# Attention between the pieces of the input projection: order q, k, v, gate, u, with layer 0's projection in plain fp32

## The chip, the cores and the metric

One core of one Trainium2 chip runs the whole program. The metric is the device time of one execution in microseconds. TensorE is written PE, VectorE DVE, ScalarE ACT, GpSimd POOL, and SyncE SP; in this program SP only starts DMA transfers.

## The reference

A trunk of two layers on 256 tokens of width 1024, all in fp32. In each layer:

```python
mod = silu(c) @ w_ada[l] + b_ada[l]                  # adaLN: sh1, sc1, g1, sh2, sc2, g2, each 1024 wide
h = rmsnorm(x, norm1_g[l]) * (1 + sc1) + sh1
z = h @ w_in[l]                                      # 1024 -> 2560: u, v (gate), q, k, v, each 512
out_a = gelu(u) * (tril(w_s) @ (rms(gelu(v)) * vnorm_g) + b_s)   # gMLP: 8 groups, chunks of 128 tokens
a = softmax(q1 @ k1.T) - lam * softmax(q2 @ k2.T)                # 4 heads, two causal maps each, per head
out_b = rms(a @ v_b) * subln_g * (1 - lam_init)
x = x + g1 * (concat(out_a, out_b) @ w_out[l])
h = rmsnorm(x, norm2_g[l]) * (1 + sc2) + sh2
x = x + g2 * (swiglu(h) if l == 0 else top2_of_8_experts(h))
```

and a last rmsnorm. The five 512-column blocks of z are numbered 0 to 4 in the order u, v (below: the gate block), q, k, v.

## The kernel before

**Weights.** All weights come from HBM in chunks of 1 MB, in the order of chunk_stream(), through a ring of 11 buffers (raw); SP starts chunk n when chunk n-11 has been used up (a wait on split_done). A matmul weight is used as a sum of two fp32r numbers: ACT copies a half chunk, rounded, to w_hi (split_hi, L734), DVE subtracts to get w_lo (split_lo, L1069), and PE makes three fp32r matmuls for one product (three(), L1552 to L1554): hi x hi, lo x hi and hi x lo. The activations are split likewise: hT_hi on ACT (L767), hT_lo on DVE (L1156). w_hi and w_lo have three buffers each, so a split waits until PE has used the one three before it.

**adaLN.** After the first four blocks, the modulation (w_ada) isn't done on PE but on DVE: one multiply-add for each 128 rows of a 512-column block into ada_acc, eight for each block (ada_half, L1121); PE then sums over the partitions with one plain fp32 matmul (ada_sum, L1580), and ACT or, for the scale blocks, DVE writes the result to mod (modulation_out). BESIDE_IN, BESIDE_OUT and BESIDE_FFN say beside which block of the main work each of these (layer, block) runs. The first four are done partly on PE with plain fp32 matmuls (ada_first, L1566 and L1571).

**Input projection.** project() goes over five blocks of z in the order u, gate, q, k, v, each in four pieces (sub); a piece is a quarter of the 1024 rows, for both token tiles, and so 12 fp32r matmuls of 512 columns. There are 20 pieces, called piece 0 to piece 19 here. Each block's two results are moved to z by ACT (z_block, L844), the first two through Gelu. Into the pieces PE puts the transposes of w_s, of q and k (before piece 19), the second half of h's transposes, and the adaLN sums. DVE and ACT go over the same pieces in their own written order. The gate block's statistics lie in the later pieces: squares on GpSimd (L620), sums on DVE (L1240), a root on ACT (L859), a reciprocal on DVE, and two multiplications for each tile on GpSimd (v_scaled, L629 and L632), after which v_done lets PE make the gMLP product (L1702).

**Attention.** It begins after piece 19. For each head: scores (L1682, L1688), row maxima on DVE (head_max, L1259), exponentials on ACT (L880), the two maps combined on DVE (head_maps, L1269 to L1277), three transposes on PE (head_map, L1712), a copy of these to aT on ACT (L887), the product with v (head_values, L1721 to L1723), and its copy and squares on ACT (L892, L897). keep_warm() fills two waits with matmuls on ones (L1587).

**Output projection.** Eight pieces as above (out_piece), the first four from the gMLP half, the last four from the attention half, which is transposed after piece 2. DVE then scales with g1 (scale_updates, y_scaled, L1175) and adds to x. One adaLN block is summed before the last piece.

**After it** come the second norm, the feed-forward of layer 0 (blocks of 256 columns, with an adaLN block beside each of the first nine), and in layer 1 the router and the experts.

Each engine has one queue in the order of the code, and the engines wait for one another on semaphores.

Of the kernel before, what the change touches and what calls it, by code (L numbers as in the profile page):

```python
# [23 lines left out]
P = 128  # L24
# [44 lines left out]
BESIDE_IN = [[(0, 4), (0, 5), (0, 6), (0, 7), (0, 8)], [None, (1, 7), (1, 8), (1, 9), (1, 10)]]  # L69
BESIDE_OUT = [(0, 9), (1, 11)]  # L70
BESIDE_FFN = [(0, 10), (0, 11), (1, 0), (1, 1), (1, 2), (1, 3), (1, 4), (1, 5), (1, 6), None, None, None]
# [8 lines left out]
def chunk_stream():  # L80

    s = [("ada", 0, j, half) for j in FIRST_ADA for half in range(2)]
    for layer in range(DEPTH):
        for j in range(INW // CB):
            for half in range(2):
                s.append(("in", layer, j, half))
                if BESIDE_IN[layer][j]:
                    s.append(("ada", *BESIDE_IN[layer][j], half))
        s += [("out", layer, 0, 0), ("out", layer, 1, 0)]
        for half in range(2):  # L90
            s += [("ada", *BESIDE_OUT[layer], half), ("out", layer, half, 1)]
# [24 lines left out]
def trunk(nc, t, out):  # L116
# [7 lines left out]

    S_IN = [0, 0]
    S_OUT = [4 * (INW // CB), 0]
# [15 lines left out]
    with ctx:  # L142
# [57 lines left out]
        vgain = sb("vgain", [P, GW], offset=at_ws + NG * P * 2)  # L200
        lam_rows = sb("lam_rows", [P, 4, DEPTH, DH], offset=base + 2 * KT * SEQ * 4 + NT * INW * 4)
# [6 lines left out]
        o = base  # L208
        qT = sb("qT", [P, NH, SEQ], offset=o); o += NH * SEQ * 4
        kT = sb("kT", [P, NH, SEQ], offset=o); o += NH * SEQ * 4  # L210
        prob = sb("prob", [P, 2, 2, 3 * P], offset=o); o += 2 * 2 * 3 * P * 4
        vsq = sb("vsq", [P, GW], offset=o); o += GW * 4
        assert o <= base + 2 * KT * SEQ * 4
# [98 lines left out]

        def score_bank(h, m):

            return bank[2 * ((h + 1) % 2) + m]

        def qk_bank(part, a):

            return bank[(4, 5, 6, 2)[2 * part + a]]

        def tr_bank(i, half, a):

            return bank[2 + a] if half == 0 else bank[(0 if i == 2 else 4) + a]


# [35 lines left out]
        z_out = sem("z_out")  # L361
# [20 lines left out]
        o_out = sem("o_out")  # L382
        lam_step = sem("lam_step")
# [109 lines left out]
        def taken(n, q):  # L493


            return 2 * n + q + 1
# [17 lines left out]
        def _(sp):  # L514
# [6 lines left out]
            for n, c in enumerate(STREAM):  # L521

                if n >= RING:
                    ahead = n + 1 if c[0] == "gate" else n
                    sp.wait_ge(split_done, freed(ahead - RING, STREAM[ahead - RING][0]))
# [40 lines left out]
        def _(pool):  # L566
# [1390 lines left out]
```

## Time and profile before

| | us |
|---|---|
| median of 3 runs | 1340.27 (1338.73 to 1341.51) |
| the profiled execution | 1338.28 |
| its span | 1336.5 |
| busy: PE | 1252.9 |
| busy: DVE | 1098.2 |
| busy: ACT | 836.9 |
| busy: POOL | 76.6 |

The profile is one execution, with the start and duration of each instruction. Times count from the start of the span; the median of the runs is 2 us above the profiled execution. Matmuls are pipelined and the end of each is modelled, so the distance between two starts tells their cost and the duration shown doesn't. A plain fp32 matmul has two records.

### The profile page before, as it was taken

The page shows a single profiled execution, that of the slowest core. Times are in us where ns is not written, and L with a number is a line of the kernel's source. Part 1 is how long each engine was busy: PE and PEld are TensorE (multiplying, and loading weights), DVE is VectorE, ACT ScalarE, POOL GpSimd, SP SyncE. Part 2 cuts the span into 40 slices and gives each one's busy share as a digit, 9 for nine tenths or more (in the row PEclk, how much of TensorE's full clock was granted, in tenths as well). Part 3 has the DMA queues.
Part 4 walks back from the last instruction along what each step waited for, and adds up shares of the span by engine and source line. Part 5 has one row for each costly group of instructions (what it writes and reads, how often), then busy time and mean ns, then how long its engine had stood idle before and what let it go on. Part 6 is the DMA issues. An engine that isn't in the chain of part 4 may idle for free.

```text
span 1336.5 us, 17720 instructions
## 1 busy us (share of the span) xinstructions
PE 1252.9 (94%) x5567; PEld 900.7 (67%) x5567; DVE 1098.2 (82%) x1379; ACT 836.9 (63%) x1186; POOL 76.6 (6%) x87
## 2 busy tenths in 40 slices
PE   5798879999989988899999999999999999999996
PEld 2576657777767766677677677676676676676664
DVE  2997777888557977688888888998988998988896
ACT  3444544444444463677777776777777777777774
POOL 2101020000011102000000000000000000000000
PEclk9899999999989999899999999999999999999999
DMA  9996557889645826599999999999999999999991
GB/s 294 388 387 225 173 176 244 285 283 337 251 157 171 278 88 218 205 360 365 369 357 367 368 361 367 365 365 366 359 367 367 361 366 370 363 368 368 375 368 60
DMA packets 277873, 409.63 MB, mean 306 GB/s; under 512 B 6676, under 2 KB 209436, under 8 KB 277572
## 3 DMA queue, kind: packets, MB, share of 16 engines
q1 hardware_dynamic: 273732, 393.82, 86.1%
q0 software_dynamic: 4096, 15.25, 3.5%
q8 instruction: 24, 0.39, 0.1%
q14 instruction: 21, 0.17, 0.0%
HBM read 401.70 MB, written 7.34 MB: 306 GB/s over the span
## 4 chain that ended last, share of the span: by engine, by line
PE 74%; DVE 12%; ACT 4%; issue 4%; SPq 3%; DMA 2%; POOL 0%; DVEq 0%; ACTq 0%; POOLq 0%
PE bank L1552 23%; PE bank L1553 23%; PE bank L1554 22%; DVE w_lo L1069 3%; DVE ada_acc L1121 2%; SPq L547 2%; ACT w_hi L734 1%; DMA raw<-in_w_ada 1%; SPq L531 1%; PE bank L1580 1%; DMA raw<-in_moe_w_up 1%; DVE more_lo L1069 1%; PE bank L1900 1%; DVE h_tok L1146 1%; DVE hT_lo L1156 1%
## 5 line engine op out<-in xcount | busy, mean ns | idle before, releaser
L1069 DVE TENSOR_TENSOR w_lo<-raw,w_hi 128x1024 fp32r<-128x1024 f32 x386 | 470.2, 1223 | 86.7 <-ACT w_hi L734 83.3
L734 ACT ACTIVATE w_hi<-raw 128x1024 fp32r<-128x1024 f32 x386 | 402.7, 1052 | 120.8 <-PE bank L1554 113.4
L1069 DVE TENSOR_TENSOR more_lo<-raw,more_hi 128x1024 fp32r<-128x1024 f32 x264 | 308.1, 1218 | 2.6 <-ACT more_hi L734 2.5
L734 ACT ACTIVATE more_hi<-raw 128x1024 fp32r<-128x1024 f32 x264 | 260.1, 1047 | 0.1
L1552 PE MATMUL bank<-w_hi,hT_hi 128*128 128x512 f32 x400 | 169.3, 423 | 24.1 <-DVE w_lo L1069 20.7
L1553 PE MATMUL bank<-w_hi,hT_lo 128*128 128x512 f32 x400 | 159.3, 398 | 0.0
L1554 PE MATMUL bank<-w_lo,hT_hi 128*128 128x512 f32 x400 | 159.2, 398 | 0.0
L1552 PE MATMUL bank<-more_hi,hgT_hi 128*96 128x512 f32 x368 | 149.8, 407 | 2.1 <-DVE more_lo L1069 2.1
L1553 PE MATMUL bank<-more_hi,hgT_lo 128*96 128x512 f32 x368 | 145.0, 394 | 0.0
L1554 PE MATMUL bank<-more_lo,hgT_hi 128*96 128x512 f32 x368 | 144.6, 393 | 0.0
L1552 PE MATMUL bank<-w_hi,hgT_hi 128*96 128x512 f32 x336 | 132.6, 395 | 0.0
L1553 PE MATMUL bank<-w_hi,hgT_lo 128*96 128x512 f32 x336 | 132.6, 395 | 0.0
L1121 DVE SCALAR_TENSOR_TENSOR ada_acc<-raw,silu_c,ada_acc 128x512 f32<-128x512 f32 x152 | 120.0, 789 | 14.4 <-DMA raw<-in_w_ada 7.9
L1554 PE MATMUL bank<-w_lo,hgT_hi 128*96 128x512 f32 x336 | 131.8, 392 | 0.0
L1552 PEld LDWEIGHTS bank<-w_hi,hT_hi 128*128 128x128 f32 x400 | 76.0, 190 | 51.1 <-DVE w_lo L1069 15.1
L1007 ACT ACTIVATE m_silu<-bank 96x256 f32<-96x256 f32 x88 | 33.3, 379 | 117.6 <-PE bank L1554 116.7
L1553 PEld LDWEIGHTS bank<-w_hi,hT_lo 128*128 128x128 f32 x400 | 76.0, 190 | 20.3 <-issue 4.1
L1554 PEld LDWEIGHTS bank<-w_lo,hT_hi 128*128 128x128 f32 x400 | 75.9, 190 | 18.6
L1552 PE MATMUL bank<-w_hi,mT_hi 128*96 128x512 f32 x192 | 76.3, 397 | 5.1 <-DVE mT_lo L1471 5.1
L1554 PEld LDWEIGHTS bank<-more_lo,hgT_hi 128*96 128x96 f32 x368 | 59.4, 162 | 25.9
L1553 PE MATMUL bank<-w_hi,mT_lo 128*96 128x512 f32 x192 | 76.2, 397 | 0.0
L1554 PE MATMUL bank<-w_lo,mT_hi 128*96 128x512 f32 x192 | 75.6, 394 | 0.0
(248 smaller groups left out, 1642.3 us busy)
## 6 DMA issues: line engine op xcount, KB each, us to landing
raw<-in_moe_w_gate SPq DMA_DIRECT2D x88, 1024.0 KB, 11.3
raw<-in_moe_w_up SPq DMA_DIRECT2D x88, 1024.0 KB, 13.6
raw<-in_moe_w_down SPq DMA_DIRECT2D x88, 1024.0 KB, 12.2
raw<-in_w_ada SPq DMA_DIRECT2D x48, 1024.0 KB, 11.2
raw<-in_w_in SPq DMA_DIRECT2D x20, 1024.0 KB, 11.6
raw<-in_ffn_w_gate SPq DMA_DIRECT2D x11, 1024.0 KB, 5.5
raw<-in_ffn_w_up SPq DMA_DIRECT2D x11, 1024.0 KB, 8.1
raw<-in_ffn_w_down SPq DMA_DIRECT2D x11, 1024.0 KB, 11.0
```

The source lines that it names most:

```text
L531: sp.dma_start(raw[:, slot, :].rearrange("p (k n) -> p k n", n=src.shape[2]), src)\
L547: sp.dma_start(raw[:, slot, :].rearrange("p (k n) -> p k n", n=src.shape[2]), src)\
L734: act.activation(like(hi_of(s)), src, ACT.Copy).then_inc(hi_done, 1)
L1007: act.activation(m_silu[0:SLOTS, :], bank[4 + b % 2][0:SLOTS, 0:FB], ACT.Silu).then_inc(m_sl, 1)
L1069: dve.tensor_tensor(like(lo_of(s)), src, like(hi_of(s).bitcast(F32)), ALU.subtract).then_inc(split_done, 1)
L1121: ins = dve.scalar_tensor_tensor(out=acc, in0=raw[:, n % RING, CB * q:CB * q + CB], scalar=silu_c[:, k:k + 1], in1=ada_bias[:, i % 2, :] i ...
L1146: dve.scalar_tensor_tensor(out=dst[:, a, cols], in0=x[:, a, cols], scalar=rstd[:, a:a + 1], in1=by, op0=ALU.mult, op1=ALU.mult)\
L1156: dve.tensor_tensor(lo[:, 4 * half:4 * half + 4, P * a:P * a + P], tr_bank(i, half, a)[:, :].rearrange("p (k n) -> p k n", k=4), hi[:, 4 * ...
L1552: pe.matmul(dst, a_hi, b_hi, start=first, stop=False)
L1553: pe.matmul(dst, a_lo, b_hi, start=False, stop=False)
L1554: return pe.matmul(dst, a_hi, b_lo, start=False, stop=last)
L1580: pe.matmul(bank[7][:, :], ones_r[:, :].bitcast(F32), ada_acc[:, i % 2, :], start=True, stop=True)\
```

## The change

The input projection takes its blocks in the order q, k, v, gate, u, in both layers. The parts of attention are written between its pieces, on each engine: q is transposed before piece 5, k before piece 9, scores of heads 0 and 1 before piece 10, and so on to head_map(3) before piece 19; the last head's values come after it. Copies of q and k out of PSUM are on ACT, those of the v and gate blocks on DVE; aT is now copied by DVE (head_turned) and single-buffered in bank 7; the Gelu of the gate block is a second step on ACT (gates_gelu). The squares and roots of both norms, and the u block's Gelu, stand at the end on ACT (roots_and_u). The squares of the gate block go one tile at a time through one buffer (vsq).

In layer 0 the projection is done by one plain fp32 matmul in place of three (direct), from raw and from an unsplit hT, whose halves ACT and DVE copy; there are no weight splits, and SP waits for in0_used instead of split_done for these chunks. The output projection begins with the attention half. BESIDE_IN of layer 1 has three adaLN blocks, (1, 9) to (1, 11), beside q, k and v; (1, 7) and (1, 8) go to the last blocks of the feed-forward; layer 1 has none beside its output projection. Layer 0 has the same adaLN blocks in the same places, but the sums of two of them now come in the output projection, and that of (0, 9) after its last piece. Tensors that lay on hT's place (qT, kT, prob, vsq) lie in mod, z and ada_acc's neighbourhood.

The diff, cut to its core:

```diff
+IN_ORDER = [2, 3, 4, 1, 0]
+Q_AT, K_AT, V_AT, G_AT, U_AT = range(5)
-BESIDE_IN = [[(0, 4), (0, 5), (0, 6), (0, 7), (0, 8)], [None, (1, 7), (1, 8), (1, 9), (1, 10)]]
-BESIDE_OUT = [(0, 9), (1, 11)]
+BESIDE_IN = [[(0, 4), (0, 5), (0, 6), (0, 7), (0, 8)], [(1, 9), (1, 10), (1, 11), None, None]]
+BESIDE_OUT = [(0, 9), None]
...
             def v_squares(layer):
-                pool.wait_ge(z_out, NT * ((INW // CB) * layer + 2))
                 for a in range(NT):
+                    pool.wait_ge(g_gelu, NT * layer + a + 1)
+                    if NT * layer + a:
+                        pool.wait_ge(vstat_done, NT * layer + a)
                     va = z[:, a, GW:2 * GW]
-                    pool.tensor_tensor(z[:, a, 4 * CB:5 * CB], va, va, ALU.mult).then_inc(v_step, 1)
+                    pool.tensor_tensor(vsq[:, :], va, va, ALU.mult).then_inc(v_step, 1)
...
# ACT
                 def exponentials(h):
                     st = hstat[:, h % 2, :]
                     act.wait_ge(negmax, NH * layer + h + 1)
+                    if h >= 2:
+                        act.wait_ge(at_mm, NH * layer + h - 1)
...
+                def roots_and_u():
+
+                    for a in range(NT):
+                        act.wait_ge(o_out, 2 * NH * (layer + 1))
+                        act.wait_ge(at_mm, NH * (layer + 1))
+                        c0 = 2 * GW
+                        act.activation(z[:, a, 3 * CB:4 * CB], z[:, a, c0:c0 + CB], ACT.Square).then_inc(osq_done, 1)
+                    then(act.activation(scratch[:, :], eps_col[:, :], ACT.Sqrt))
+                    act.wait_ge(vstat_done, NT * (layer + 1))
+                    act.activation(gstat[:, 16:32], gstat[:, 0:16], ACT.Sqrt, bias=eps_col[:, 0:1],
+                                   scale=1.0 / GD).then_inc(vstd_done, 1)
...
+                for piece in range(20):
...
+                    if piece in (14, 15):
+                        exponentials(piece - 14)
+                    if piece == 17:
+                        exponentials(2)
+                    if piece == 18:
+                        exponentials(3)
+                        then(act.activation(scratch[:, :], eps_col[:, :], ACT.Gelu_apprx_tanh))
+                    if piece == 19:
+                        gates_gelu()
+                    if layer and piece > 1:
+                        in_hi(layer, piece)
+                    beside(3 * layer, piece)
                 head_out(0)
+                out_hi(0)
                 head_out(1)
+                out_hi(1)
+                head_out(2)
+                head_out(3)
+                roots_and_u()
                 transposed_hi(hT_hi, 3 * layer + 1, 0)
...
# DVE
+            def transposed(i, half):
+
+                dve.wait_ge(tr_mm, 4 * i + 2 * half + 2)
+                dve.tensor_copy(hT[:, 4 * half:4 * half + 4, P:2 * P],
+                                tr_bank(i, half, 1)[:, :].rearrange("p (k n) -> p k n", k=4)).then_inc(tr_lo, 2)
...
+                def head_turned(h):
+
+                    dve.wait_ge(at_mm, NH * layer + h + 1)
+                    if h:
+                        dve.wait_ge(o_mm, NH * layer + h)
+                    dve.tensor_copy(aT[:, :], bank[7][:, 0:3 * P]).then_inc(at_out, 1)
...
+                for piece in range(20):
+                    t, half, q = piece // 4, piece // 2 % 2, piece % 2
+                    if piece % 4 == 0 and t >= 2:
+                        modulation_out(ada_no[0] - (1 if BESIDE_IN[layer][t - 1] else 0))
+                    if piece == 14:
+                        copy_block(V_AT, v_out)
+                    if piece == 18:
+                        copy_block(G_AT, g_out)
+                    if layer and piece > 1:
+                        in_lo(layer, piece)
+                    beside(3 * layer, piece)
+                    if BESIDE_IN[layer][t]:
+                        ada_half(half, (2 * q, 2 * q + 1))
...
+                    if piece == 12:
+                        head_max(0)
+                    if piece == 13:
+                        head_max(1)
+                    if piece == 14:
+                        head_maps(0)
+                    if piece == 15:
+                        head_maps(1)
+                        head_max(2)
+                    if piece == 16:
+                        head_turned(0)
+                    if piece == 17:
+                        head_max(3)
+                    if piece == 18:
+                        head_maps(2)
+                    if piece == 19:
+                        head_maps(3)
+                head_turned(1)
                 out_lo(0)
+                head_turned(2)
                 out_lo(1)
+                head_turned(3)
+                gate_sums()
...
+                dve.wait_ge(vstd_done, layer + 1)
+                dve.reciprocal(gstat[:, 0:16], gstat[:, 16:32]).then_inc(vrstd_done, 1)
...
# PE
+                def direct(t, sub, a, kk):
+
+                    n = WHERE[("in", 0, IN_ORDER[t], sub // 2)]
+                    k = 2 * sub + kk
+                    c0 = CB * (k % 4)
+                    return pe.matmul(in_bank(t, a)[:, :], hT[:, k, P * a:P * a + P], raw[:, n % RING, c0:c0 + CB],
+                                     start=(k == 0), stop=(k == KT - 1))
...
+                    if piece == 10:
+                        pe.wait_ge(qk_out_a, 3 * (layer + 1))
+                        pe.wait_ge(qk_out_v, layer + 1)
+                        scores(0)
+                        scores(1)
+                    if piece == 13:
+                        pe.wait_ge(exp_done, 4 * (NH * layer + 1))
+                        scores(2)
+                    if piece == 14:
+                        head_map(0)
+                    if piece == 15:
+                        pe.wait_ge(exp_done, 4 * (NH * layer + 2))
+                        scores(3)
+                    if piece == 17:
+                        head_values(0)
+                        head_map(1)
+                    if piece == 18:
+                        head_values(1)
+                        head_map(2)
+                    if piece == 19:
+                        head_values(2)
+                        head_map(3)
...
+                head_values(3)
+                pe.wait_ge(v_done, NT * (layer + 1))
                 pe.wait_ge(ws_out, 2 * (layer + 1))
...
+                keep_warm(WARM_HEAD, 3)
+                transposes(tr, 0, lambda a, k: mix_tile(a, k + 4), lambda a: pe.wait_ge(ob_done, NH * (NT * layer + a + 1)))
+                keep_warm(WARM_HEAD, 3)
                 pe.wait_ge(tr_lo, 4 * tr + 2)
                 out_piece(0)
                 out_piece(1)
+                pe.wait_ge(ua_done, 8 * (layer + 1))
+                transposes(tr, 1, lambda a, k: mix_tile(a, k - 4), lambda a: None)
...
                 for piece in range(4, 8):
                     out_piece(piece)
-                    if piece == 6:
-                        ada_sum()
+                if BESIDE_OUT[layer]:
+                    ada_sum()
```

## Rows read from the trace of the kernel before

**Rows 1.** Busy time by stage: us, busy us (records) of each engine, granted clock, DMA share, GB/s

```profile
48.20:115.80 67.60, 65.54 (x281) 51.39 (x282) 60.01 (x71) 32.37 (x41) 9.73 (x7) 0.97 1.06 384
115.80:142.90 27.10, 19.83 (x127) 15.20 (x125) 18.31 (x61) 17.43 (x66) 0.00 (x0) 0.94 0.17 64
142.90:169.70 26.80, 24.89 (x107) 19.35 (x108) 22.61 (x32) 13.02 (x19) 1.30 (x1) 1.00 0.77 252
405.80:471.00 65.20, 63.62 (x280) 49.52 (x280) 54.85 (x62) 30.26 (x38) 9.92 (x7) 1.00 0.73 240
471.00:494.80 23.80, 17.40 (x125) 13.84 (x124) 16.41 (x56) 17.02 (x65) 0.00 (x0) 1.00 0.19 61
494.80:521.50 26.70, 24.77 (x107) 19.27 (x108) 20.04 (x29) 10.88 (x17) 1.29 (x1) 1.00 0.70 225
```

**Rows 2.** The chain of waits: start us, us, what

```profile
170.10 0.69 DVE y_scaled L1175
...
408.92 0.87 PE bank L1601 x8
...
485.34 1.61 ACT prob L880 x8
```

**Rows 3.** Timeline of PE, plain fp32 matmuls of the first adaLN: start us, us, instruction

```profile
30.08 3.74 PE L1566 MATMUL bank<-raw,silu_b 128*128 128x512 f32 x8
33.66 1.02 PE L1571 MATMUL bank<-ada_acc,ones_r 128*128 128x512 f32 x2
```

**Rows 4.** Timeline of PE, fp32r matmuls in layer 0's projection, first and last of 35

```profile
72.61 0.40 PE L1553 MATMUL bank<-w_hi,hT_lo 128*128 128x512 f32 x1
...
80.55 0.40 PE L1554 MATMUL bank<-w_lo,hT_hi 128*128 128x512 f32 x1
```

**Rows 5.** Timeline of PE after two gaps, 384.44 and 479.94

```profile
384.44 0.76 PE L1552 MATMUL bank<-w_hi,fT_hi 128*128 128x512 f32 x1 [3.04 <-DVE w_lo L1069]
...
390.13 0.47 PE L1553 MATMUL bank<-w_hi,fT_lo 128*128 128x512 f32 x1
...
479.94 0.52 PE L1712 MATMUL bank<-ident_r,prob 128*128 128x128 f32 x3 [1.96 <-DVE prob L1277]
480.39 0.93 PE L1682 MATMUL bank<-kT,qT 64*128 64x128 f32 x8
```

**Rows 6.** Timeline of PE, layer 1's attention stage

```profile
471.74 0.93 PE L1682 MATMUL bank<-kT,qT 64*128 64x128 f32 x8 [0.61 <-DVE kT L1250]
...
473.19 0.93 PE L1682 MATMUL bank<-kT,qT 64*128 64x128 f32 x8
...
485.39 0.49 PE L1721 MATMUL bank<-z,aT 128*128 128x128 f32 x2 [0.58 <-ACT aT L887]
```

**Rows 7.** Timeline of DVE in layer 0

```profile
41.86 1.29 DVE L1156 TENSOR_TENSOR hT_lo<-bank,hT_hi 128x512 fp32r<-128x512 f32 x2 [0.16 <-DVE mod L1096]
...
119.00 1.15 DVE L1259 TENSOR_REDUCE hstat<-bank 128x1 f32<-128x128 f32 x4 [0.40 <-PE bank L1688]
...
124.56 0.18 DVE L1269 RECIPROCAL hstat<-hstat 128x4 f32<-128x4 f32 x1 [0.17 <-DVE mod L1096]
...
125.55 0.75 DVE L1277 SCALAR_TENSOR_TENSOR prob<-prob,hstat 128x128 f32<-128x128 f32 x2
```

**Rows 8.** Timeline of ACT, a table load and the root behind it

```profile
101.56 1.28 ACT L859 ACT_TABLE_LOAD   x1
102.86 0.31 ACT L859 ACTIVATE gstat<-gstat,eps_col 128x16 f32<-128x16 f32 x1
```

**Rows 9.** Timeline of GpSimd, first and last of four products in layer 0

```profile
103.82 1.04 POOL L629 TENSOR_TENSOR z<-z,gstat 128x512 f32<-128x512 f32 x1 [24.05 <-DVE gstat L1245]
...
108.30 1.62 POOL L632 TENSOR_TENSOR z<-z,vgain 128x512 f32<-128x512 f32 x1
```

**Rows 10.** The page, costliest groups: line, operation, xcount | busy us, mean ns | idle before

```profile
L1069 DVE TENSOR_TENSOR w_lo<-raw,w_hi 128x1024 fp32r<-128x1024 f32 x386 | 470.2, 1223 | 86.7 <-ACT w_hi L734 83.3
L734 ACT ACTIVATE w_hi<-raw 128x1024 fp32r<-128x1024 f32 x386 | 402.7, 1052 | 120.8 <-PE bank L1554 113.4
```

More of the change, by code:

```diff
@@ L123, in trunk, with direct_no @@
     EWHERE = {c: n for n, c in enumerate(EXPERT)}
+    DIRECT = [c[0] == "in" and c[1] == 0 for c in STREAM]
+    SPLIT_NO = [n - sum(DIRECT[:n]) for n in range(N0 + 1)]
+    def direct_no(n):
+        return sum(DIRECT[:n]) + 1
     S_IN = [0, 0]
-    S_OUT = [4 * (INW // CB), 0]
+    S_OUT = [0, 0]
     S_FFN = S_OUT[0] + 4 * (D // CB)
@@ L920, in _ @@
-                out_hi(0)
-                head_out(3)
-                head_sums(3)
-                act.wait_ge(osq_done, NT * NH * (layer + 1))
-                act.activation(gstat[:, 40:48], gstat[:, 32:40], ACT.Sqrt, bias=eps_col[:, 0:1],
-                               scale=1.0 / DV).then_inc(ostd_done, 1)
-                for piece in range(1, 8):
+                for piece in range(2, 8):
                     out_hi(piece)
@@ L930, in _ @@
                         transposed_hi(hT_hi, 3 * layer + 1, 1)
-                    if piece == 6:
+                        if BESIDE_IN[layer][4]:
+                            modulation_next()
+                    if piece == 6 and BESIDE_OUT[layer]:
                         modulation_next()
@@ L1199, in _ @@
                     norm(0, SC1, SH1, h_tok, range(2))
-            transposed_lo(hT_hi, hT_lo, 0, 0)
+            transposed(0, 0)
             modulation_out()
@@ L1652, in _, with turned @@
+            def turned(layer, part):
+                for a in range(NT):
+                    for h in range(NH):
+                        c0 = 2 * GW + NH * DV * part + DV * h
+                        last = pe.transpose(qk_bank(part, a)[:, P * h:P * h + P], z[:, a, c0:c0 + DV], ident[:, :])
+                    last.then_inc(qk_mm, 1)
             pe.wait_ge(consts, 6)
@@ L1690, in scores, with head_map @@
                     last.then_inc(sc_mm, 1)
-                pe.wait_ge(qk_out_a, NT * (layer + 1))
-                pe.wait_ge(qk_out_v, NT * (layer + 1))
-                scores(0)
-                pe.wait_ge(z_out, NT * (INW // CB) * (layer + 1))
-                scores(1)
+                def head_map(h):
+                    pe.wait_ge(a_done, NH * layer + h + 1)
+                    if h:
+                        pe.wait_ge(at_out, NH * layer + h)
+                    for i in range(3):
+                        last = pe.transpose(bank[7][:, P * i:P * i + P], prob(h, 0, slice(P * i, P * i + P)), ident[:, :])
+                    last.then_inc(at_mm, 1)
@@ new lines, in mixer_turned, with bank_free @@
+                def mixer_turned():
+                    pe.wait_ge(mixer_in, 48 * (layer + 1))
+                    for half in range(2):
+                        for g in range(4):
+                            last = pe.transpose(bank[4 + half][:, P * g:P * g + P], ws_raw[:, 4 * half + g, :], ident[:, :])
+                        last.then_inc(ws_mm, 1)
+                def bank_free(t, a):
+                    done = (q_out, k_out, v_out, g_out)
+                    if a == 0 and t >= 2:
+                        pe.wait_ge(done[t - 2], NT * (layer + 1))
+                    if a == 1 and t >= 1:
+                        pe.wait_ge(done[t - 1], NT * layer + 1)
```

513 lines of the change are left out of this document (268 added, 245 removed).

## The prediction

> **What bounds the kernel now.** First I cut the span into stages [rows 1]. In each layer's input projection TensorE (PE) is busy 97% (65.54 of 67.60 us, 63.62 of 65.20). Then comes the attention stage: 27.1 and 23.8 us, in which DVE, ACT and PE are each busy for about two thirds and none is the bound; the heads' chain through all three is. The output projection, 26.8 and 26.7 us, is PE again. This attention stage is what the change can win. The chain of waits [rows 2] and the single engines' timelines [rows 3 to 10] give the prices; the reader is to see there what each instruction costs and how far apart PE's matmuls start.
>
> **Prices.** Plain fp32: eight records from 30.08 to 33.66 [rows 3], two to a matmul, so 0.895 us each at most; each record alone is about 0.43, so 0.86, which I take. The fp32r matmul: 34 steps from 72.61 to 80.55 [rows 4], 0.2335 us. A piece (a quarter of a 512-column block, both token tiles) was 12 fp32r matmuls, 2.80 us, and stays so in layer 1; in layer 0 it becomes 4 plain ones, 3.44 us. Eight transposes 0.87 [rows 2]. A head's scores 1.45 (471.74 to 473.19) and its values about 0.7 [rows 6]; three map transposes about 0.4, as eight take 0.87. Row maxima 1.15+0.17, call it 1.4; maps 1.74 (124.56 to 126.30) [rows 7]; exponentials 1.61 [rows 2]; an ACT table load 1.28, about 1.5 with the small instruction that asks for it, and a root of 16 columns 0.31 [rows 8]; a split 1.05 on ACT and 1.22 on DVE [rows 10]; a 128x512 copy some 0.65 on DVE (two hT_lo subtractions took 1.29 [rows 7]) and some 0.6 on ACT, about half a split.
>
> **Layer 0, start.** Piece 0 waited for the fourth split and began at 48.2. It now needs only a copy of the transposed tile, in the place of the subtraction that DVE began at 41.86 [rows 7]: about 42.6, a gain of 5.6 us. If the first pieces' weights are late by as much, nothing is gained here; the third chunk's split on DVE isn't on this way, and the stage moved 384 GB/s [rows 1], one chunk in 2.7 us against the 6.9 us in which two pieces use it, so I take the whole gain.
>
> **Layer 0, projection.** 80 plain matmuls 68.8; 32 transposes 3.5; three adaLN sums at 0.86, 2.6; scores 5.8; maps 1.6; values of three heads 2.1: 84.4 us. Waits: the fourth head's exponentials need head 1's map to have left (wait on at_mm), and DVE turns head 1 (head_turned(1)) only after the fourth head's maps. From PE's head_map(1), 1.6+1.74+0.6 us and small steps against a piece of 3.44: 0.6 to 1 us. So 85.2, ending at 127.8. Without this the splits' removal (20 of 1.05 and 1.22) saves nothing: they lay beside PE.
>
> A rule bears on this. The rows say that one plain matmul costs 3.7 fp32r ones and replaces three. The Trainium skill (FP8 and Floating Point Precision, TensorE Precision Notes) says that true fp32 takes four passes through the array. Read as four fp32r steps that would be 0.934 us, an estimate, and 5.9 us more for the 80; the trace nearly agrees, with 0.86 to 0.895.
>
> **The tail, both layers.** PE cannot make the gMLP product before v_done, and the code puts it behind everything: last head's values 0.7; ACT's copy 0.5, squares 1.2, table load 1.5, root 0.3; DVE's reciprocal 0.25; GpSimd's four multiplications, 6.1 us from 103.82 to 109.92 [rows 9] with DVE at work beside them, 4.2 if each were like the first (1.04); I take 5.3, as DVE mostly rests. PE has nothing for 9 us, and then runs at the lower clock (1.2 instead of 2.4 GHz): after the 3.04 us gap before 384.44, thirteen matmuls took 5.69 us to 390.13, 0.43 each [rows 5]. The product is 1.75 warm, 3.5 so. Then eight warming matmuls 2.1, transposes and the conversion 2.6. Sum from the end of the last piece to the first output piece: 18.0 us (16 to 20). Layer 0's output begins at 145.8, not 142.9: +2.9.
>
> **Layer 0, output.** Eight pieces 22.4, eight transposes 0.87, two sums 1.7: 25.0 against 26.8, of which PE was busy 24.9 [rows 1] (no split is late any more, and in the new order DVE's work for a piece, 1.22+1.5 with two adaLN steps, is under PE's 2.8): -1.8. But block (0,9) is summed after the last piece, and DVE's next work is queued behind it: sum 0.95, its scaling 0.7, gu_lo 1.2, so the second pair of y_scaled starts 2.9 us after the last piece where it started 0.4 after it (170.10 [rows 2], the stage ending at 169.7): +2.5. Layer 0 in all: +3.6.
>
> **Feed-forward.** Two adaLN blocks come into its last blocks: 16 DVE operations that have room, one sum on PE's path (+0.86), one inside the 3.04 us gap before 384.44 [rows 5]. This shortens the gap to 2.2 us. The clock survived a gap of 1.96 (the scores after it took 0.93 for eight records, as always) [rows 5, 6], and was lost after 3.04. Kept, it returns 2.65 us (5.69 less 13 x 0.2335). 2.2 is nearer to 1.96: I take -1.7, with +0.9 as the other end.
>
> **Layer 1, projection.** PE's own work: 56.0 + 3.5 + 2.6 + 5.8 + 1.6 + 2.1 = 71.6. Here splits and heads share the queues of ACT and DVE, in an order written out. After head_map(1) PE does piece 17 (2.8 us) and then head_values(1) waits for head_turned(1). Behind it: ACT exponentials(3) 1.6, load of the Gelu table 1.5, in_hi(18) 1.05; DVE in_lo(18) 1.22, head_maps(2) 1.74, in_lo(19) 1.22, head_maps(3) 1.74, copy 0.6: 10.8 us with small steps. PE stands 8.0 us; the clock falls after that, as it did after 3.04, and the next piece costs 1.7 more. Copies of the v and gate blocks hold PE another 0.3. 81.6 us, and the tail 18.0: 99.6 from the first piece to the first output piece, where it was 89.0 (405.8 to 494.8) [rows 1]: +10.6. Output: 22.4+0.87 = 23.3, no sum in it, against 26.7: -3.4. Layer 1: +7.2.
>
> A load is also where rule and row part. The loads here take 1.28 us and the root behind one starts at once [rows 8]. The Trainium skill (ScalarE: Activation LUTs, What ACT_TABLE_LOAD costs) gives about 2.66 us for a switch with its drain. By that the layer 1 wait and both tails would each be 1.4 longer, an estimate, 4.1 us in all.
>
> **Sum.** 3.6 - 1.7 + 7.2 = +9.1 us. What follows is unchanged and moves as a whole. The profiled execution took 1338.28 (span 1336.5), so it would take 1347.4; the median of the runs is 1340.27, 2 us more, so I predict 1349.4.
>
> **The rivals.** (A) ACT and DVE get so far ahead that PE never waits for a head or for v_done. Worth 0.8 + 9.7 + 0.3 in the projections and 2 x (9+1.75) in the tails, 32.3 us: 1317. It becomes faster than before when 12 of these 32 go. For it: DVE was busy 60.0 of 67.6 us [rows 1], of which 20 splits of 1.22 go, so 36 of the new 85. Against: both waits are chains that begin at a PE instruction (head_map(1); the last values), so being ahead does not help. 20% for a good part of it, some 1330. (B) Only the wait in layer 1 is missing, as PE is held earlier, by DVE's late copy of the gate block for instance, and nothing later is: -9.7 or somewhat less, 1341. Against: that hold doesn't shorten the chain after head_map(1). 12%. (C) Worse: GpSimd's squares and scalings and DVE block one another. With DVE at work GpSimd's four products took 6.1 us, not four times the first one's 1.04 [rows 9]; plus 0.895 a matmul (+2.8), the clock lost at each wait, and the lost clock of the feed-forward kept (+2.6): 1358. 16%. (D) The forecast: 52%.
>
> **How the numbers follow.** The forecast's own ends: plain matmul +2.8; layer 1's wait 5 to 11; tails 16 to 20 each; feed-forward +0.9: 1343 to 1357. The range reaches to B and into A and C: 1337 to 1359, leaving out most of A and the end of C. 0.2% is 2.7 us, about what this measurement can tell from no change. Faster by more: A and the low end of B, 0.22. Within: most of B, the low edge of D, 0.10. Slower: 0.68.
>
> **What would show it.** Plain matmuls 0.86 us apart; piece 0 at 42.6; layer 0's last projection piece ending near 128; a PE gap of 8 us in layer 1 before head_values(1) and one of 9 before the gMLP product in both layers, with granted clock at half after them; no split waits in the outputs; the gap before 384.44 with a sum in it. I'm wrong if these gaps are small, or if plain matmuls come closer than 0.8 us.

## The result, and the profile after

The changed kernel takes 1351.9 us (median of 4 runs, 1350.57 to 1352.42), the kernel before 1340.62 beside it (4 runs, 1338.73 to 1341.51): ratio 1.0084, 95% interval 1.0067 to 1.0102. Timed again on another chip it was 1349.68 against 1336.11, ratio 1.0103 (1.0086 to 1.012). The change makes the kernel about 0.9% slower. The forecast was 1349.4 us, with 1337 to 1359 as its range.

The profiled execution of the changed kernel has a span of 1350.3 us, 13.8 more than before. First the stages again, the view that [rows 1] showed of before: TensorE (PE), its weight loads, VectorE (DVE), ScalarE (ACT) and GpSimd (POOL) busy in each stretch, then the granted clock, the share of the DMA engines and GB/s. In order: layer 0's projection with attention, its tail up to the first output piece, its output, the feed-forward, then layer 1's projection, tail and output.

```profile
43.50:129.40 85.90, 84.29 (x276) 41.86 (x277) 57.18 (x112) 22.56 (x61) 4.88 (x5) 1.00 0.92 331
129.40:148.30 18.90, 10.19 (x48) 8.78 (x46) 8.94 (x15) 9.46 (x16) 4.62 (x4) 0.73 0.52 168
148.30:173.40 25.10, 25.10 (x110) 19.70 (x110) 20.57 (x29) 11.22 (x16) 1.31 (x1) 1.00 0.50 166
187.50:397.90 210.40, 202.93 (x867) 159.43 (x868) 162.41 (x193) 95.55 (x122) 1.68 (x3) 0.98 0.81 282
410.80:495.10 84.30, 74.19 (x357) 58.35 (x358) 61.86 (x104) 37.73 (x75) 2.15 (x3) 0.94 0.58 190
495.10:513.70 18.60, 9.89 (x47) 8.57 (x46) 9.58 (x16) 9.42 (x16) 5.61 (x5) 0.72 0.00 0
513.70:537.10 23.40, 23.40 (x106) 18.93 (x106) 13.13 (x19) 8.36 (x14) 1.30 (x1) 1.00 0.55 180
```

Both outputs are full to the last tenth of a microsecond, where splits were late before. In both tails PE is busy for about half of the time. In layer 1's projection PE is idle for 10 of 84 us; in layer 0's, which has the same attention in it, for 1.6. The PE timeline says where (start, duration, line, operation, out<-in, and in brackets the idle time before it with what ended it):

```profile
43.56 3.67 PE L1822 MATMUL bank<-raw,hT 128*128 128x512 f32 x8 [0.56 <-issue]
...
47.94 7.03 PE L1822 MATMUL bank<-raw,hT 128*128 128x512 f32 x16
...
120.50 0.46 PE L1796 MATMUL bank<-z,aT 128*128 128x128 f32 x2 [1.55 <-ACT z L921]
...
138.97 3.79 PE L1901 MATMUL bank<-z,wsT 128*128 128x128 f32 x16 [8.71 <-POOL z L675]
...
173.35 1.02 PE L1713 MATMUL bank<-ada_acc,ones_r 128*128 128x512 f32 x2
...
392.05 0.47 PE L1685 MATMUL bank<-w_hi,fT_hi 128*128 128x512 f32 x1 [2.12 <-DVE w_lo L1148]
392.35 0.39 PE L1686 MATMUL bank<-w_hi,fT_lo 128*128 128x512 f32 x1
...
445.79 0.93 PE L1771 MATMUL bank<-kT,qT 64*128 64x128 f32 x8 [1.50 <-DVE kT L1404]
...
485.24 0.80 PE L1796 MATMUL bank<-z,aT 128*128 128x128 f32 x2 [8.47 <-DVE aT L1377]
...
504.61 3.79 PE L1901 MATMUL bank<-z,wsT 128*128 128x128 f32 x16 [8.71 <-POOL z L675]
```

Four things are to be seen. Plain fp32: sixteen records, eight matmuls, lie between 47.94 and the next operation at 54.81, 0.86 us each. Layer 1 has the foreseen stall before head 1's values (8.47) and both layers the one before the gMLP product (8.71), whose sixteen records then take 3.79 us. The feed-forward's last gap is 2.12 and no longer 3.04, and the matmuls behind it follow at 0.23 us, where [rows 5] showed 0.43. And layer 1 has a wait of 1.50 before its first scores that the prediction has nowhere.

The chain of waits through layer 1's stall (start, duration, what):

```profile
473.64 0.34 PE bank L1786 x3
474.07 0.32 ACT z L912
474.43 1.36 ACT z L912 x6
475.81 1.28 ACT L988
477.33 1.06 ACT w_hi L777
478.42 1.23 DVE w_lo L1148
479.77 0.80 DVE hstat L1360
480.60 0.56 DVE z L1363 x2
481.18 0.75 DVE z L1367 x2
481.93 1.14 DVE w_lo L1148
...
484.24 0.48 DVE z L1367
484.72 0.48 DVE aT L1377
485.24 0.80 PE bank L1796 x2
```

Head 1's map has left PE at 473.97, and its turned copy (the second last row) needs nothing else. All between is other work that stands in the queue ahead of it: exponentials of head 3, the Gelu table load (L988) and a split on ACT, two splits and two heads' maps on DVE.

Where the 13.8 us are, by stage, from the PE timelines of both executions:

| from, to | before | after | difference | forecast |
|---|---|---|---|---|
| h's second group of transposes to the first projection matmul | 10.34 | 4.85 | -5.5 | -5.6 |
| that to the first feed-forward matmul | 133.05 | 144.01 | +11.0 | +9.2 |
| that to layer 1's first projection matmul | 224.58 | 223.26 | -1.3 | -1.7 |
| that to the router's first transposes | 121.55 | 132.21 | +10.7 | +7.2 |
| that to the end | 809.1 | 807.3 | -1.8 | 0 |
| start of the span to that group of transposes | 37.88 | 38.71 | +0.8 | 0 |

The last row is scatter: the second execution of the same kernel had 36.62 there.

### The profile page after: what moved, and what is told of

It is laid out like the page before. It is cut to its first block, busy times and chain, and to the rows that moved or that the text cites. A ratio compares the mean times of both kernels' runs of the same rounds, so it can differ in the third digit from the quotient of the medians.

```text
span 1350.3 us, 17527 instructions
## 1 busy us (share of the span) xinstructions
PE 1261.1 (93%) x5487; PEld 886.6 (66%) x5487; DVE 1085.2 (80%) x1375; ACT 813.9 (60%) x1139; POOL 72.0 (5%) x87
## 3 DMA queue, kind: packets, MB, share of 16 engines
q1 hardware_dynamic: 273732, 393.82, 85.2%
## 4 chain that ended last, share of the span: by engine, by line
PE 72%; SPq 9%; DVE 8%; issue 4%; ACT 3%; DMA 2%; POOL 1%; DVEq 0%; ACTq 0%; POOLq 0%
PE bank L1685 20%; PE bank L1686 20%; PE bank L1687 20%; SPq L588 8%; PE bank L1822 5%; DVE w_lo L1148 2%; DVE ada_acc L1200 1%; DMA raw<-in_w_ada 1%; ACT w_hi L777 1%; PE bank L1713 1%; SPq L572 1%; DMA raw<-in_moe_w_up 1%; DVE more_lo L1148 1%; PE bank L1720 1%; PE bank L2071 1%
## 5 line engine op out<-in xcount | busy, mean ns | idle before, releaser
L1148 DVE TENSOR_TENSOR w_lo<-raw,w_hi 128x1024 fp32r<-128x1024 f32 x366 | 444.8, 1220 | 92.7 <-ACT w_hi L777 89.1
L777 ACT ACTIVATE w_hi<-raw 128x1024 fp32r<-128x1024 f32 x366 | 382.3, 1052 | 109.4 <-PE bank L1687 103.3
L1685 PE MATMUL bank<-w_hi,hT_hi 128*128 128x512 f32 x320 | 135.1, 422 | 8.9 <-DVE w_lo L1148 5.3
L1200 DVE SCALAR_TENSOR_TENSOR ada_acc<-raw,silu_c,ada_acc 128x512 f32<-128x512 f32 x152 | 113.9, 749 | 21.5 <-DMA raw<-in_w_ada 14.7
L1686 PE MATMUL bank<-w_hi,hT_lo 128*128 128x512 f32 x320 | 127.5, 399 | 0.0
L1687 PE MATMUL bank<-w_lo,hT_hi 128*128 128x512 f32 x320 | 127.4, 398 | 0.0
L1685 PEld LDWEIGHTS bank<-w_hi,hT_hi 128*128 128x128 f32 x320 | 61.0, 191 | 26.9 <-DVE w_lo L1148 8.1
L1685 PEld LDWEIGHTS bank<-more_hi,hgT_hi 128*96 128x96 f32 x368 | 59.4, 161 | 23.4 <-DVE more_lo L1148 3.4
L1686 PEld LDWEIGHTS bank<-more_hi,hgT_lo 128*96 128x96 f32 x368 | 59.6, 162 | 19.9
```

What stands on the lines that cost most here:

```text
L777: act.activation(like(hi_of(s)), src, ACT.Copy).then_inc(hi_done, 1)
L1148: dve.tensor_tensor(like(lo_of(s)), src, like(hi_of(s).bitcast(F32)), ALU.subtract).then_inc(split_done, 1)
L1200: ins = dve.scalar_tensor_tensor(out=acc, in0=raw[:, n % RING, CB * q:CB * q + CB], scalar=silu_c[:, k:k + 1], in1=ada_bias[:, i % 2, :] i ...
L1685: pe.matmul(dst, a_hi, b_hi, start=first, stop=False)
L1686: pe.matmul(dst, a_lo, b_hi, start=False, stop=False)
L1687: return pe.matmul(dst, a_hi, b_lo, start=False, stop=last)
```

## The experiments

Ten runs. Each kernel was timed beside the kernel before, and stands as a ratio to it; the changed kernel is at 1.0084 and 1.0103, so at about 1.009. Where the intervals of some 0.15% on either side don't reach, the stages of the traces decide.

**The changed kernel again.** Unchanged, on a second chip.

> The changed kernel as it is, timed again beside the kernel before on another chip, since the edits to it are compared through their ratios to the kernel before. Theory: the ratio of the first result holds, 1.0084 within .0015, and the first projection matmul starts at 41.9 us of the span, as in five of the six kernels derived from it, where the first profile had 43.56. Rival: the first result was some 1.6 us high through its late start: ratio 1.007.

Ratio 1.0103 (1.0086 to 1.012); first projection matmul at 41.47, span 1347.5, every stage within 0.6 us of the first execution's, both stalls again 8.47 and 8.72. The ratio lies just above the 1.0084 +/- 0.0015 that was expected, with overlapping intervals, and the rival's 1.007 is outside: the first profile's start, 2 us later, didn't make the loss. In microseconds the loss is 11.3 in the first timing and 13.6 in the second.

**Head 1 before head 3** (heads).

```
 ACT: pieces 18, 19:  in_hi(layer, piece)
-     piece 18: exponentials(3); Gelu load     piece 19: gates_gelu()
-     head_out(0)  out_hi(0)  head_out(1)
+     head_out(0)  exponentials(3); Gelu load  gates_gelu()  head_out(1)  out_hi(0)
 DVE: piece 18:
+     head_turned(1)
      head_maps(2)
 ...
-     head_turned(1)  out_lo(0)  head_turned(2)
+     head_turned(2)  out_lo(0)
```

> The changed kernel with only the order on ScalarE and VectorE altered: ScalarE's halves of the splits of pieces 18 and 19 ahead of head 3's exponentials, and head 1's turned maps ahead of head 2's maps on VectorE. Theory: the 8.5 us stall before head 1's values in layer 1 is queueing behind work that isn't needed for it; it goes (-8.5), with the half clock behind it (-1.7), and the 1.55 us stall in layer 0 (-1.5): 1340 us (1338 to 1344). Rival: the stall is supply, VectorE's whole work of these pieces (two halves of splits and maps, by hundreds of ns each) is too much for the 11 us there are, so it moves to the next piece or to the tail: -0 to -4, 1348 to 1352 us.

Ratio 0.9991 (0.9983 to 1.0), 12 runs: 1.0% under the changed kernel, 12 to 15 us. The theory's 8.5 + 1.7 + 1.5 = 11.7 us was a little too small, and the rival's 0 to 4 is refused. The PE timeline of this run (columns as above; the code's line numbers are two lower), with head 1's values in the first and the third row:

```profile
116.51 0.38 PE L1794 MATMUL bank<-z,aT 128*128 128x128 f32 x2
...
440.92 0.93 PE L1769 MATMUL bank<-kT,qT 64*128 64x128 f32 x8 [1.50 <-DVE kT L1402]
...
471.74 0.38 PE L1794 MATMUL bank<-z,aT 128*128 128x128 f32 x2
...
488.88 3.78 PE L1899 MATMUL bank<-z,wsT 128*128 128x128 f32 x16 [8.71 <-POOL z L675]
```

No idle time is left before head 1's values (471.74) in layer 1, nor in layer 0 (116.51), and the values run at full clock. From layer 1's first piece to the product it is 82.93 us instead of 93.78: 10.85, the 8.47 of the stall and 2.4 of half clock behind it (PE at 1.2 GHz instead of 2.4). Layer 0 gives 1.8. All 8.5 us were queueing, with ACT and DVE able to do the same work in another order. Which part of the gain is ACT's order and which DVE's isn't shown, as both changed in one run. Together they already take the changed kernel to the time of before.

**The gate's statistics earlier** (tail).

```
 ACT: ...head_out(2)
+     Sqrt load; wait vstat_done; root of the gate's 16 sums -> vstd_done
      head_out(3)
      roots_and_u()          (no Sqrt load and gate root in it any more)
 DVE: head_turned(1)
+     gate_sums tile 0
      out_lo(0)  head_turned(2)
+     gate_sums tile 1
      out_lo(1)  head_turned(3)
+     wait vstd_done; reciprocal -> vrstd_done
      (gate_sums and this reciprocal no longer behind it)
```

> The changed kernel with the gate's statistics moved ahead: ScalarE's Sqrt table load and root between the exponentials' copies instead of at the end, VectorE's two sums earlier, and the reciprocal right behind head 3's turned maps. Theory: between the last projection piece and the gMLP product the chain root, reciprocal, normalised z sets the 8.7 us gap in either layer; some 4.5 us of it go per layer (-9), and a shorter gap may give back 1 to 2 us of half clock per layer: 1341 us (1338 to 1344). Rival: another work of the tail ends last in its place (head 3's maps or the copies of the head outputs), and -0 to -3 is left: 1349 to 1352 us.

Ratio 1.0007 (0.9998 to 1.0016), 12 runs: 0.9% under the changed kernel, 10 to 13 us.

```profile
131.30 2.05 PE L1902 MATMUL bank<-z,wsT 128*128 128x128 f32 x16 [3.06 <-POOL z L675]
...
382.13 0.44 PE L1688 MATMUL bank<-w_lo,fT_hi 128*128 128x512 f32 x1
382.37 0.63 PE L1686 MATMUL bank<-w_hi,fT_hi 128*128 128x512 f32 x1
...
490.82 3.13 PE L1902 MATMUL bank<-z,wsT 128*128 128x128 f32 x16 [4.03 <-POOL z L675]
```

The gaps are 3.06 and 4.03 instead of 8.71. What is left is GpSimd's four multiplications of the normalisation (L672, L675), 4.7 us in a row, which now start before PE's last values have ended. The product after 3.06 took 2.05 us, after 4.03 it took 3.13. By stages: -8.5 in layer 0, -5.3 in layer 1. The theory's 4.5 us of gap in each layer came as 5.7 and 4.7, and its 1 to 2 us of clock as 2.8 and 1.1 (from the product to the first output matmul, 6.47 and 8.06 us instead of 9.31 and 9.13). The middle rows show a new thing, 1.5 us lost in the feed-forward: see the last section.

**Only the clock of the tail** (warmtail).

```
 PE: head_values(3)
+    keep_warm(36, 3)
     wait v_done ...
```

> The changed kernel with 36 filler matmuls on TensorE in the gap between head 3's values and the gMLP product, which nothing waits for. The gap itself stays. Theory: the granted clock stays at 2.4 GHz through it, and product (3.79 us for 8 matmuls, 1.75 at full clock), warming matmuls (3.33 for 8, against 1.75) and what follows take half: product -2.0, of which the warming ahead of the transposes gives nothing back, so -2 to -4 over the two layers, 1348 to 1350 us. Rival: the clock behind the gap costs nothing, because what follows waits for VectorE and GpSimd anyway: 1351.9 +/- 1.

Ratio 1.0067 (1.0054 to 1.008). The product starts no earlier behind the last values, but takes 2.05 us in place of 3.79 in both layers:

```profile
137.46 2.05 PE L1902 MATMUL bank<-z,wsT 128*128 128x128 f32 x16 [0.56 <-POOL z L675]
```

From stage to stage it is 2.8 us less in layer 0 and 2.35 in layer 1, and the routed part is 1.4 longer than in the changed kernel's first execution, 1.1 than in its second. A part of the half clock has only moved: 32 matmuls that gather the tokens for the experts took 7.12 us here and 5.92 there. The timing says 2 to 5. The theory's -2 to -4 holds: of the tail's 18.8 us some 2.5 are the clock, 8.7 are the wait, and the rest is PE's own work.

**The sum one piece earlier** (lastsum).

```
 for piece in range(4, 8):
     out_piece(piece)
-if BESIDE_OUT[layer]: ada_sum()
+    if piece == 6 and BESIDE_OUT[layer]: ada_sum()
```

> The changed kernel with the sum of adaLN (0, 9) on TensorE one piece earlier in layer 0's output, ahead of the last piece. Theory (the forecast's term of 2.5 us): what follows needs the sum's scale, y_scaled comes 2.9 us after the last output matmul in the changed kernel and .4 in the kernel before, so the next stage starts 2.5 us earlier: ratio to the changed kernel .998, 1349.4 us on the chip of the first result. Rival (the norm's chain after the last piece hides the sum, which was late anyhow): 0 +/- .5, and the stage after starts 14.2 us behind the last piece as now.

Ratio 1.009 (1.0075 to 1.0105), not distinguishable from the changed kernel. In the trace the second pair of y_scaled starts at 172.19, 0.4 us after the last output matmul's end, where the changed kernel has it at 176.40, 2.9 after. But the sum now stands on PE ahead of the last piece and costs its 0.86 us there, which the theory left out. From the first output matmul to the first feed-forward matmul it is 37.64 us, against 39.29 and 39.26 in the changed kernel's two executions: -1.65, two thirds of the expected 2.5. Layer 0's whole stretch from its first projection matmul to the feed-forward is 141.44 us instead of 144.01 and 143.46; what goes beyond the 1.65 lies ahead of the output, where the edit changes nothing. The stages after it are within 0.5 us of the changed kernel's first execution. By the timing the gain stays open.

**Fillers in the kernel before** (ffnwarm). The kernel before, not the changed one.

```
 for q in range(4):
     if q == 3 and b and BESIDE_FFN[b - 1]: ada_sum()
+    if q == 3 and b == NBLK: keep_warm(4, 4)
```

> The kernel before, with four filler matmuls on TensorE in the 3.04 us gap at the end of layer 0's FFN (384.44, behind which the granted clock falls to 1.2 GHz and returns at 390.13). Nothing is waited for. Theory: what the change gained there came from the sum of adaLN standing in that gap, which kept the clock; the fillers do the same, -2.6 us, ratio to the kernel before .998. Rival: the clock falls all the same, or the fillers delay the matmuls behind them: 0 to +1 us, ratio 1.000 to 1.001.

Ratio 0.9981 (0.9972 to 0.999), 11 runs: 2.5 us faster than the kernel before, from four matmuls that compute nothing.

```profile
382.16 1.18 PE L1587 MATMUL bank<-ones_r 128*128 128x512 f32 x4
385.44 0.47 PE L1552 MATMUL bank<-w_hi,fT_hi 128*128 128x512 f32 x1 [2.11 <-DVE w_lo L1069]
385.76 0.39 PE L1553 MATMUL bank<-w_hi,fT_lo 128*128 128x512 f32 x1
```

The gap shrinks from the 3.04 of [rows 5] to 2.11, and the clock stays. From here to the fillers that wait for the next norm's root it is 10.17 us instead of 12.82, -2.65; the stretch before the gap, with the fillers in it, is 0.6 longer. So something in the gap is enough for the gain that the changed kernel has in its feed-forward; that the adaLN block is done earlier isn't needed for it.

**Layer 0 with splits in the new order** (split0).

```
-DIRECT = [c[0] == "in" and c[1] == 0 for c in STREAM]
+DIRECT = [False for c in STREAM]
 PE, layer 0: direct(t, sub, a, kk)  ->  three(...) on hi_of, lo_of, as in layer 1
 ACT, DVE, layer 0: in_hi, in_lo for each piece, as in layer 1
```

> Layer 0's projection goes back to three fp32r products from split chunks; the new order of pieces and the adaLN part in layer 1's mixer stay. Theory (the forecast's): TensorE's own work falls by 80 x (.86 - 3 x .2335) = 12.8 us, but the first projection matmul waits for the splits again (48.2 instead of 43.6, +4.7), and VectorE and ScalarE, now splitting in layer 0 as well, are as late with head 1's maps as in layer 1 (8.5 instead of 1.6, +6.9, and +1.7 of half clock behind it): -12.8 + 4.7 + 6.9 + 1.7 = +.5, so 1352 us (1350 to 1355), and the stall before head 1's values in layer 0 is 7 to 9 us long. Rival (the order costs layer 0 nothing, and the loss is the price of plain fp32): -12.8 + 4.7 = -8.1, 1344 us, with the stall still under 2 us.

Both theories fail. Ratio 1.0225 (1.021 to 1.0241): 1.3% slower than the changed kernel. First the window from the first projection matmul to the third of the new waits, then these waits on the PE timeline:

```profile
47.30:116.70 69.40, 63.09 (x287) 48.26 (x287) 61.43 (x103) 30.61 (x57) 0.57 (x1) 0.94 0.94 345
```

```profile
84.92 0.93 PE L1771 MATMUL bank<-kT,qT 64*128 64x128 f32 x8 [1.76 <-DVE kT L1404]
...
98.26 0.50 PE L1685 MATMUL bank<-w_hi,hT_hi 128*128 128x512 f32 x1 [1.76 <-DVE z L1306]
...
116.71 0.50 PE L1685 MATMUL bank<-w_hi,hT_hi 128*128 128x512 f32 x1 [2.79 <-DVE z L1306]
...
135.59 0.80 PE L1796 MATMUL bank<-z,aT 128*128 128x128 f32 x2 [11.83 <-DVE aT L1377]
```

DVE is busy 61.4 of 69.4 us (89%). A split of 1.22 and two adaLN steps of together 1.5 make 2.7 us of each piece's 2.80, and the maxima, maps and copies have no room: waits for kT, for the v and gate blocks, and 11.83 us before head 1's values, where the changed kernel has 1.55 in this layer and the theory said 7 to 9. The clock of 0.94 in this window is half clock in its first 5.0 us, which the kernel before has too, and for some 3 us behind the wait for kT. Plain fp32 in layer 0 is what keeps the order as written from losing another 17 us (5.5 at the start, 11.3 from the first projection matmul to the feed-forward): for 12.8 us more on PE (80 matmuls of 0.86 for 240 of 0.2335) it takes 24.8 off DVE (busy 1085.2 us in the changed kernel, 1110.0 here).

**All edits of order** (all), and **the same with splits in layer 0** (all_split). all = heads + tail + lastsum, and the copy of kT in piece 11 ahead of that piece's split:

```
 DVE: piece 11:
+     wait qk_mm; kT copy
      in_lo(layer, piece)
      ada_half(...)
-     wait qk_mm; kT copy
```

> The changed kernel with the edits on the queues together: ScalarE's halves of splits ahead of head 3's exponentials and head 1's turned maps ahead of head 2's, the gate's statistics earlier, the sum of adaLN (0, 9) before the last output piece, and the copy of kT ahead of its piece's split. Theory: the losses stand in series, so the gains add up: 12.4 + 10.3 measured alone, 2.5 and 1.5 (the wait before layer 1's scores) by their stalls, less 1 to 2 where the first two both counted head 3's chain: 25 us under the changed kernel, ratio to the kernel before .989 to .992. Rival: once head 1's stall is gone, head 3's maps and turned maps set the tail and the second gain is mostly lost: ratio .995 to .998.

> The same as the run with all the queue edits, but layer 0's projection in three fp32r products from split chunks. It asks whether plain fp32 pays in a schedule without the avoidable waits. Theory: it does, because VectorE's 1.22 us of split for each of 20 pieces of 2.80 us, with 1.44 us of adaLN in most, leaves no room for kT, the maxima, maps and copies: TensorE's 12.8 us less work are lost to waits on VectorE (over 6 us outside the heads), 2.3 us of half clock at the start and 4.7 us of later start: 3 to 10 us slower than the run with all edits. Rival: with the heads' order mended, splitting is cheaper than plain fp32 by 12.8 - 4.7 - 2.3 = 5.8: 4 to 6 us faster than it.

all: 1325.24 us, ratio 0.9911 (0.9896 to 0.9925); 0.9% faster than the kernel before and 1.8% faster than the changed one. all_split: 1329.37, ratio 0.9939 (0.9925 to 0.9954), 4.1 us more on the same chip.

```profile
130.28 3.79 PE L1900 MATMUL bank<-z,wsT 128*128 128x128 f32 x16 [3.72 <-POOL z L675]
...
473.56 0.49 PE L1795 MATMUL bank<-z,aT 128*128 128x128 f32 x2 [0.87 <-DVE aT L1375]
...
478.52 3.79 PE L1900 MATMUL bank<-z,wsT 128*128 128x128 f32 x16 [4.03 <-POOL z L675]
```

The gains add nearly in full: the wait before layer 1's scores is gone from the list, head 1's stall too, and 0.87 us stand before head 3's values. Layer 1 is 116.04 us long, 5.5 less than in the kernel before. In all_split the first projection matmul comes 5.5 us later after h's transposes, and from there to the feed-forward it is 0.7 us shorter (134.49 against 135.23): the 12.8 us less work on PE are given back almost whole in waits for DVE and half clock. Plain fp32 pays by 4 to 5 us, all of it through the earlier start. This compares the two in one order of the queues, which was mended on the traces with plain fp32. In all_split PE still waits 1.77 and 2.78 us in layer 0 for DVE's copies of the v and gate blocks; whether splits with an order of their own would come out ahead isn't tested.

**With fillers in what is left of the tail** (best): all and keep_warm(14, 3) behind head_values(3).

> The run with all queue edits, and 14 filler matmuls on TensorE in the gap of 3.7 and 4.0 us that is left between head 3's values and the gMLP product. Theory (the filler run on the changed kernel gave 2.8 and 2.4 us in the two layers): the granted clock stays at 2.4 GHz through the gap, the product takes 2.05 us instead of 3.79 and the fillers behind it half, -1.7 to -2.6 per layer, 3.5 to 5 us under the run with all edits: ratio to the kernel before .987 to .989. Rival: the chain behind the product waits for VectorE's part, and only 0 to 1 us comes of it: ratio .990 to .9915.

1320.9 us, ratio 0.9892 (0.9875 to 0.9908), 28.8 us under the changed kernel on the same chip. The product takes 2.05 us in both layers; they are 2.4 us shorter each than in all. The timing gives back about half of this: 0.9892 against 0.9911 is 2.5 us, the intervals overlap, and the ratio stays just above the expected 0.987 to 0.989. The routed part is 1.4 us longer than in all (808.15 against 806.75), with the gathering matmuls at 6.71 us instead of 5.71, as in warmtail. Its ratio is the lowest of the ten runs.

## Why the prediction was right, by its steps

- **Prices.** Plain fp32 0.86, a piece 3.44, fp32r 0.2335: as read. The trace shows no matmul at 0.895 or 0.934.
- **Start** -5.6: measured -5.5.
- **Layer 0, projection** 85.2: 85.9. The size is nearly right, the wait was misnamed. It is 1.55 us and ends with ACT's head_out(0), not with DVE's turned copy. On the ACT timeline:

```profile
117.34 1.28 ACT L988 ACT_TABLE_LOAD   x1
...
118.87 1.15 ACT L928 ACTIVATE z<-z 128x512 f32<-128x512 f32 x2
119.93 0.42 ACT L921 ACTIVATE z<-bank 128x128 f32<-128x128 f32 x2
```

  The copy of head 0 stands behind the Gelu load and the gate's Gelu, and it frees the bank that head 1's values need. The turned copy (L1377 on DVE, 0.55 us from 119.11) ends at 119.66, 0.7 us after PE fell idle at 118.95, which is the wait that was forecast; ACT's copy adds the rest. The prediction followed only at_mm. In layer 1 DVE is later, so there the named chain holds.
- **Tail** 18.0 in either layer: 18.8 in both (129.44 to 148.28, 495.07 to 513.74 gives 18.7). The gap of 9 is 8.7, and the product is 3.44 from its start to the next (138.97 to 142.41) for 3.5. The sum took the eight fillers behind the product at full clock, 2.1; they took 3.16 and 2.98, since the half clock went on into them.
- **Output, layer 0** 25.0, and +2.5 for the sum after the last piece: 25.1, and 2.9 us against 0.4. Moved ahead of the last piece, the sum gave 1.65, as its 0.86 is then paid there.
- **Feed-forward** -1.7: -1.3. The clock survived in this execution. The gap was 2.12; the choice from 1.96 and 3.04 passed over a third row of the same trace, and as the last section shows, the same gap lost the clock in two other runs.
- **Layer 1, projection** 81.6: 84.2. This is the term that was mis-sized. The stall is 8.47 for 8.0. The half clock behind it costs 2.4, not 1.7, since the values and the map behind the stall run at half clock too (0.80 for the values' first record pair where 0.38 is usual). And 1.50 us before the first scores weren't in the sum:

```profile
442.17 1.22 DVE L1148 TENSOR_TENSOR w_lo<-raw,w_hi 128x1024 fp32r<-128x1024 f32 x1
443.31 1.60 DVE L1200 SCALAR_TENSOR_TENSOR ada_acc<-raw,silu_c,ada_acc 128x512 f32<-128x512 f32 x2
444.95 0.69 DVE L1404 COPY kT<-bank 128x512 f32<-128x512 f32 x1
```

  On the DVE timeline the copy of kT comes behind the split and the adaLN steps of piece 11, while PE has only piece 10 to do meanwhile. The prediction set DVE's work for a piece against PE's in the outputs; in layer 1's projection it asked this only for head 1's chain, not for kT's copy. In the run with the copy first (all) the wait is gone.
- **Output, layer 1** 23.3: 23.3.
- **What follows moves as a whole:** it didn't. The router's first matmuls took 1.89 us instead of 3.35 in before, at full clock; 1.8 us came back that the forecast didn't have. So the misses partly cancel: layer 0 +1.9, feed-forward +0.4, layer 1 +3.5, routed part -1.8; the remaining +0.8 is the start of the span.
- **Rivals.** A was rightly refused for the order as written. Its argument for room on DVE was mis-sized, though: it took 36 of 85 us, which leaves out the heads' own steps, and DVE was busy 57.18 of 85.90. And its counter-argument that being ahead does not help, as both waits are chains from a PE instruction, holds only for the order as written. Of the 32 us that A names, the edits of order brought back 23 to 26 in all, about 3 of these from the sum and the copy of kT, which A doesn't name; with fillers it is 28.8 (best). B asked for a missing wait in layer 1: the wait is there. C's blocking wasn't seen, GpSimd's four multiplications took 4.8 us in the tail (499.78 to 504.6, 1.05 and 1.26 us each), under the 5.3 taken. C's 0.895 us a matmul didn't come either.
- **What the prediction had not weighed at all:** that splits in layer 0 could bind DVE. It says that removing them saves nothing because they lay beside PE. In the new order this fails, as split0 shows. For the old order, where attention stood by itself, no run tests it.

## What to carry to other kernels

When a stage of small dependent steps is folded into a stage that PE fills, the steps' queues decide: list for each engine what stands between a step's input and the step in program order, and put what PE waits for next ahead of everything with slack. A few lines moved on two engines were worth 12 to 15 us here, as much as the whole change cost. Extra work on the engine that seems to be the bound can be cheap if it unloads the one that feeds it: ask for each piece's sum on every engine, not only for the stage's. And where a gap can't be closed, a few fillers that keep the clock cost little (0.6 us in ffnwarm) and gave 2.5 us in the kernel before. In the best kernel they gave 4.8 us by the two layers' stages and about 2.5 by the timing.

## What the runs showed of the hardware

- The feed-forward's gap of 2.12 us stood in eleven executions (ten with the sum in it, one with fillers). In nine the clock stayed. In two (tail and split0) it fell, and not at the gap: as the rows of tail at 382.13 and 382.37 show, five matmuls at 0.23 us followed first, then eight at 0.43. So a gap's length alone doesn't say whether the clock falls. The forecast's choice, "nearer to 1.96", was luck in part, worth 1.5 us.
- The kernel before had a third gap of this size, which the forecast didn't use: 2.77 us in layer 0's attention.

```profile
126.44 0.52 PE L1712 MATMUL bank<-ident_r,prob 128*128 128x128 f32 x3 [2.77 <-DVE prob L1277]
126.89 1.18 PE L1682 MATMUL bank<-kT,qT 64*128 64x128 f32 x8
```

  The scores behind it took 1.18 us instead of 0.93: the clock fell here too, about 1 us after the gap. In all_split the matmuls behind a gap of 2.78 (112.49) stood 0.43 us apart at once. With these the forecast's 2.2 lay about halfway between a gap that kept the clock (1.96) and one that lost it (2.77). In split0 even a gap of 1.76 (84.92) was followed by half clock, 1.7 us later (88.58 to 89.53, 0.43 us apart), and a second one of 1.76 (98.26) was not.
- After a gap of 3.06 (tail) the gMLP product of layer 0 ran at full clock, 2.05 us; after 3.72 in the same place (all) at half, 3.79; 4.03 gave 3.13 once (tail, layer 1) and 3.79 once (all, layer 1); and in the feed-forward of the kernel before 3.04 had lost it [rows 5].
- A table load is 1.28 us each time, also where work waits right behind it (475.81 in the chain above, 497.58 before the Sqrt). The Trainium skill (ScalarE: Activation LUTs, What ACT_TABLE_LOAD costs) gives about 2.66 us for a switch with its drain; in this kernel the next ACT instruction starts 0.01 to 0.02 us behind the load wherever nothing else holds it up, and the split behind the load at 475.81 starts 0.24 us behind it, so the measurement decides for 1.28.
